# Seven adaLN units of the own stage as dot products on VectorE, with the stage's jobs in a new order

## The chip, the cores and the metric

The kernel runs on the 8 cores of one Trainium2 chip, the same program on each with its own part of the data. The metric is the device time in microseconds of the slowest core. Engines are named as in the profile: PE is TensorE's matmul (PEld its weight load), DVE is VectorE, ACT is ScalarE, POOL is GpSimd, SP is SyncE, which here only issues DMAs. All are queues in order: what waits holds back what stands behind it on its engine.

## The reference, cut to what matters

One layer of a diffusion backbone. 2048 latent tokens are modulated by `c`, 256 context tokens by `c_ctx`; both need six vectors of 1024 (shift, scale and gate, twice) from one product with a 1024 x 6144 matrix:

```python
def adaln_params(cond, ada_w, ada_b):
    mod = jax.nn.silu(cond) @ ada_w + ada_b
    return jnp.split(mod, N_MOD, axis=-1)

def block(x, cond, ...):
    sh1, sc1, g1, sh2, sc2, g2 = adaln_params(cond, ada_w, ada_b)
    h = modulate(rms_norm(x, n1), sh1, sc1)
    out, k, v, s_f, s_b = mixer(h, ...)      # gated linear attention beside softmax attention
    x = x + g1[:, None, :] * out
    h = modulate(rms_norm(x, n2), sh2, sc2)
    x = x + g2[:, None, :] * swiglu(h, w1, w3, w2)
```

Every core computes all of `mod` for both conditions. Only `sh1` and `sc1` are needed before the mixer; the other four come into use after the attention.

## The kernel before, in words

The program has four stages, each a block of five instruction streams, with a barrier between them: shared projections (keys and values of all tokens, 0 to 351 us on the profiled core), the **own stage** (352 to 503 us: gated linear attention and the queries for the core's own 256 latent and 32 context rows), attention (to about 650 us), and output projection with FFN.

The matrix `ada_w` is cut in 24 units of 256 columns, 1 MB each. Units 0 to 7 (`sh1`, `sc1`) are done in the shared stage. Units 8 to 23 are done in the own stage, on PE: `ada(n)` (L1583) multiplies the two columns of silu(c), 128x2 for each of 8 chunks, with the unit's 128x256 chunks in f32, which the profile shows as 16 matmuls. The result is a row of 2x256 in PSUM. ACT copies it out (`row`, L1294), and a `fold` (L1572) on PE transposes it back in four small matmuls to columns on partitions. After the last fold DVE adds the bias for all sixteen units at once (L1411, the last work of the stage) and forms the modulation factors (L289).

Beside these units the stage has a list of jobs, `OWN_ORDER`, written out by hand (`own_order`, L97). Every engine runs through the same list and does its part of each job, so the list is the order of each queue:

- `split i`: ACT copies a weight unit (`w_hi`, L220), DVE takes the remainder (`w_lo`, L226). The parts go into a ring of two slots. Group 3 and 4 are query weights, group 2 the output gate's.
- `own i m`: PE multiplies row tile m (three tiles: two latent, one context) with split i, 24 matmuls (L80 to L82); ACT evicts, for groups 3 and 4 into one of two slots `qrow`.
- `inc m`, `turn m`, `add m`: the cumulated gates (PE L1458, three exponentials on ACT L1228), the scaled queries and keys on DVE (L1316, L1319) with PE's transpositions (L1476, L1480), and the chunk states (PE L1491, L1497), whose operand `ke` comes from POOL (L1424). POOL's whole stream begins with a wait for seven constants that SP loads in this stage (L1200).
- `ctxa n`, `ctxb n`: the context's gates and state contributions: PE L1525, ACT's exponential L1269, DVE's `cke` (L1357), PE L1537. `states`: the chain of 32 small DVE operations over the chunk states (L1342, L1348).
- `q kv m`: norm and rotation of a query tile: 9 or so DVE operations from L1385 to L1407, with a power on POOL (L1445) in the middle. `pairs`, `out m`, `mix m`: the intra-chunk part (DVE L1330), the output with its norm (DVE L1368 to L1378, POOL L1434) and its transposition.

Units travel through three slots of 1 MB (`slot_of`, `load_unit` L171): unit k of the stage takes slot k mod 3, and SP, in order, issues its load when the slot's previous unit has been used up (PE's product for an adaLN unit, `w_lo` for a weight unit). The first waits of SP in the stage are followed by the seven constants (L1200), 1.4 MB, behind them the next units.

Of the kernel before, what the change touches and what calls it, by code (L numbers as in the profile page):

```python
# [15 lines left out]
P = 128  # L16
# [21 lines left out]
HD = 64  # L38
# [15 lines left out]
ADA_FIRST = 2 * D_MODEL // UNIT  # L54
W_A = KV + L2
# [41 lines left out]
def own_order():  # L97

    order = [("split", 3), ("ada",), ("inc", 0), ("own", 3, 0), ("turn", 0), ("split", 2), ("ada",), ("inc", 1), ("own", 3, 1), ("add", 0), ("ada",), ("turn", 1), ("inc", 2),
             ("own", 2, 0), ("add", 1), ("scan", 0), ("turn", 2), ("ada",), ("ctxa", 0), ("own", 2, 1), ("states", 0), ("q", 0, 0), ("ada",), ("ctxb", 0), ("ctxa", 1),  # L100
             ("own", 2, 2), ("pairs", 0), ("ada",), ("ctxb", 1), ("own", 3, 2), ("silu", 0), ("split", 4), ("ctxa", 2), ("ada",), ("q", 0, 1), ("out", 0), ("ctxb", 2),
             ("ctxa", 3), ("pairs", 1), ("own", 4, 0), ("ada",), ("q", 0, 2), ("ctxb", 3), ("mix", 0), ("out", 1), ("own", 4, 1), ("pairs", 2), ("ada",), ("q", 1, 0),
             ("mix", 1), ("own", 4, 2), ("out", 2), ("ada",), ("q", 1, 1), ("mix", 2), ("ada",), ("ada",), ("q", 1, 2), ("ada",), ("ada",), ("ada",), ("ada",)]
    full, n = [], ADA_FIRST
# [6 lines left out]
    assert n == N_ADA  # L111
    full.append(("fold", N_ADA - 1))
    return full
# [5 lines left out]
OWN_UNITS = [("in", 4 + job[1]) if job[0] == "split" else ("ada", job[1]) for job in OWN_ORDER if job[0] in ("split", "ada")]  # L119
# [14 lines left out]
SPLIT_UNITS = [u for u in UNITS if u[0] != "ada"]  # L134
# [36 lines left out]
def load_unit(sp, g, n):  # L171
# [40 lines left out]
def ring_at(g, u, part):  # L212
    return part[:, (OWN_SPLITS.index(u[1] - 4) if u[0] == "in" else LATE_NO[u]) % W_RING, 0:unit_size(u)]
# [124 lines left out]
def shared_projections(nc, g):  # L338
# [3 lines left out]
    with ExitStack() as stack:  # L342
# [139 lines left out]
        with nc.Block() as block:  # L482

            @block.sync
            def _(sp):
# [65 lines left out]
                for n in range(STAGES):  # L551
                    load_unit(sp, g, AT[FIRST_OWN] + n)
                for par in range(2):
# [7 lines left out]
            def _(act):  # L561
# [6 lines left out]
                act.wait_ge(s.c_silu, 1)  # L568
# [1839 lines left out]
```

## Time and profile before

| | us |
|---|---|
| median of 3 runs (lowest, highest) | 957.12 (956.69, 958.85) |
| the profiled execution | 952.8 |
| its span, slowest core (core 2) | 950.4 |
| spans of the 8 cores | 930.7 to 950.4 |
| own stage on core 2, first to last barrier | 352 to 503 |

The profile comes from one execution, taken on the slowest core. Its page gives busy time by engine and the costliest groups; the trace behind it answers for a window, a line or an engine. In a timeline the number in brackets is how long the engine stood idle before the instruction, with the instruction that released it. A window's row gives length, then busy time of PE, PEld, DVE, ACT and POOL with their instructions, the granted TensorE clock as a share of full speed, the DMA engines' mean busy share and the GB/s that they moved.

### The profile page before, as it was taken

To read this page: it belongs to the slowest core of one execution; us is meant where nothing else is said; L and a number is where in the kernel's file an instruction comes from. 1 tells how busy PE (TensorE), PEld (TensorE's weight loads), DVE (VectorE), ACT (ScalarE), POOL (GpSimd) and SP (SyncE) were. 2 spreads that over 40 slices of the span, in tenths; PEclk is the share of its full clock that TensorE was granted. 3 is DMA by queue.
4 is the path that set the end of the run, shared out by engine and by line. 5 is a ranking of instruction groups with operands and counts; after the bars stand their busy time and mean duration, and the time that the engine had idled before them with its cause. 6 is when DMAs were issued, how large, how long until landed. Compare 5 with 4: busy or idle time off the path is not lost. (4 is left out here: it accounts for less than half of the span.)

```text
span 950.4 us, 15518 instructions; the slowest of 8 cores (930.7 to 950.4 us)
## 1 busy us (share of the span) xinstructions
PE 811.5 (85%) x5052; PEld 698.7 (74%) x5052; DVE 482.7 (51%) x821; ACT 404.6 (43%) x673; POOL 226.2 (24%) x211
## 2 busy tenths in 40 slices
PE   1739999989997788999994799992979999998995
PEld 0538888888887676677743577772969999998995
DVE  2663357887776743165422546626344444434433
ACT  2674566444433442214102377783353434423331
POOL 2033345454431000005210278791000000000000
PEclk9959999999999879799995699995868999997997
DMA  8981368555345309133347500002414444534441
GB/s 252 333 259 56 101 174 234 173 173 174 100 144 147 100 17 300 45 116 129 112 144 239 209 1 1 1 1 68 160 45 137 174 146 165 173 110 122 153 153 50
DMA packets 44749, 128.07 MB, mean 135 GB/s; under 512 B 6176, under 2 KB 27264, under 8 KB 36096
## 3 DMA queue, kind: packets, MB, share of 16 engines
q1 hardware_dynamic: 42512, 126.32, 41.7%
q10 hardware_dynamic: 1840, 0.66, 0.3%
q8 instruction: 43, 0.70, 0.3%
q14 instruction: 34, 0.28, 0.1%
q0 software_dynamic: 320, 0.10, 0.1%
HBM read 117.11 MB, written 9.96 MB: 134 GB/s over the span
## 5 line engine op out<-in xcount | busy, mean ns | idle before, releaser
L226 DVE TENSOR_TENSOR w_lo<-stage,w_hi 128x2048 fp32r<-128x2048 f32 (+1 forms) x43 | 87.7, 2044 | 73.4 <-ACT w_hi L220 73.4
L220 ACT ACTIVATE w_hi<-stage 128x2048 fp32r<-128x2048 f32 (+1 forms) x43 | 73.7, 1718 | 113.0 <-PE f_p L82 109.5
L80 PE MATMUL f_p<-f_h_hi,w_hi 128*128 128x288 f32 x352 | 108.1, 307 | 3.8 <-DVE f_h_lo L2042 3.4
L81 PE MATMUL f_p<-f_h_lo,w_hi 128*128 128x288 f32 x352 | 107.6, 306 | 0.0
L82 PE MATMUL f_p<-f_h_hi,w_lo 128*128 128x288 f32 x352 | 107.3, 305 | 0.0
L1695 POOL TENSOR_TENSOR t_tlo<-t_prob,t_thi 128x1024 fp32r<-128x1024 f32 (+1 forms) x38 | 87.3, 2315 | 70.9 <-ACT t_thi L1736 70.9
L80 PEld LDWEIGHTS f_p<-f_h_hi,w_hi 128*128 128x128 f32 x352 | 70.3, 200 | 5.8 <-issue 5.8
L2074 POOL TENSOR_TENSOR f_rs<-f_ms,neg_half 128x1 f32<-128x1 f32 (+1 forms) x6 | 3.2, 548 | 293.3 <-DVE f_ms L2019 293.3
L82 PEld LDWEIGHTS f_p<-f_h_hi,w_lo 128*128 128x128 f32 x352 | 70.6, 201 | 0.0
L81 PEld LDWEIGHTS f_p<-f_h_lo,w_hi 128*128 128x128 f32 x352 | 70.6, 200 | 0.0
L80 PE MATMUL f_p<-f_gated_hi,w_hi 128*128 128x288 f32 x176 | 54.1, 307 | 4.6 <-DVE w_lo L226 4.6
L81 PE MATMUL f_p<-f_gated_lo,w_hi 128*128 128x288 f32 x176 | 53.6, 305 | 0.0
L82 PE MATMUL f_p<-f_gated_hi,w_lo 128*128 128x288 f32 x176 | 53.5, 304 | 0.0
L1583 PE MATMUL b_p<-stage,cond_silu 128*2 128x256 f32 x192 | 50.3, 423 | 2.4 <-PEq L2229 1.5
L1734 ACT ACTIVATE t_prob<-t_ps 128x1024 f32<-128x1024 f32 (+1 forms) x38 | 37.7, 993 | 26.1 <-PE t_ps L1882 24.7
L1757 DVE TENSOR_REDUCE t_mx<-t_pm 128x1 f32<-128x512 f32 x48 | 32.4, 688 | 31.2 <-PE t_pm L1832 30.6
L984 POOL TENSOR_TENSOR a_km<-a_kqn,a_cs 128x64 f32<-128x64 f32 x36 | 22.0, 630 | 108.4 <-DVE a_kqn L848 108.4
L1736 ACT ACTIVATE t_thi<-t_prob 128x1024 fp32r<-128x1024 f32 (+1 forms) x38 | 39.0, 1027 | 3.5
L1062 PE MATMUL a_p_mo<-a_ke,a_xm 128*128 128x256 f32 x168 | 40.2, 391 | 0.0
L1583 PEld LDWEIGHTS b_p<-stage,cond_silu 128*2 128x2 f32 x192 | 16.9, 92 | 31.2 <-issue 12.9
L80 PE MATMUL a_p_a<-a_sh_hi,a_h_hi 128*128 128x288 f32 x128 | 39.1, 306 | 0.3 <-DVE a_kvl L804 0.3
L2052 DVE TENSOR_TENSOR f_gated<-f_silu,f_p 128x288 f32<-128x288 f32 x22 | 10.0, 455 | 56.6 <-PE f_p L82 56.6
(386 smaller groups left out, 2295.3 us busy)
## 6 DMA issues: line engine op xcount, KB each, us to landing
stage<-up_units SPq DMA_DIRECT2D x22, 1024.0 KB, 4.9
stage<-ada_units SPq DMA_DIRECT2D x14, 1024.0 KB, 6.1
stage<-down_units SPq DMA_DIRECT2D x16, 704.0 KB, 4.4
a_xs<-x_rows SPq DMA_DIRECT2D x18, 512.0 KB, 4.8
a_x<-x_tiles SPq DMA_DIRECT2D x18, 512.0 KB, 4.6
a_xm<-x_rows SPq DMA_DIRECT2D x14, 512.0 KB, 5.0
first_units<-ada_units SPq DMA_DIRECT2D x6, 1024.0 KB, 23.3
keys_d<-a_kst SPq DMA_DIRECT2D x18, 256.0 KB, 4.0
```

The costliest lines, as they stand in the source:

```text
L80: pe.matmul(out, ah, bh, start=first, stop=False, skip_group_check=skip)
L81: pe.matmul(out, ah, bl, start=False, stop=False, skip_group_check=skip)
L82: return pe.matmul(out, al, bh, start=False, stop=last, skip_group_check=skip)
L220: act.activation(ring_at(g, u, g.w_hi), staged(g, u), ACT.Copy).then_inc(g.s.w_hi, 1)
L226: dve.tensor_tensor(ring_at(g, u, g.w_lo), staged(g, u), ring_at(g, u, g.w_hi).bitcast(F32), ALU.subtract).then_inc(g.s.w_lo, 1)
L984: last = pool.tensor_tensor(to[:, :, e, :], a[:, :, 1 - e, :], b[:, :, e, :], ALU.mult)
L1062: last = pe.matmul(summed(k), xm[:, n % 2, k * P:(k + 1) * P], flat(ke[:, :, :]), start=n % 2 == 1 and k % 2 == 0, stop=n % 2 == 0, skip_g ...
L1583: last = pe.matmul(row_bank(n), g.cond_silu[:, k, :], staged(g, ("ada", n))[:, k * UNIT:(k + 1) * UNIT], start=k == 0, stop=k == KC - 1)
L1695: pool.tensor_tensor(tlo[:, n % RING, :, 0:w], prob[:, n % RING, :, 0:w], thi[:, n % RING, :, 0:w].bitcast(F32), ALU.subtract).then_inc(s. ...
L1734: act.activation(prob[:, n % RING, :, 0:w], p_s[n % 2][:, :].rearrange("p (i q) -> p i q", i=2)[:, :, 0:w], ACT.Exp).then_inc(s.p_exp, 1)
L1736: act.activation(thi[:, n % RING, :, 0:w], prob[:, n % RING, :, 0:w], ACT.Copy).then_inc(s.p_hi, 1)
L1757: dve.tensor_reduce(mx[:, v % 2, h, c:c + 1], bank[:, :], AX.X, ALU.max).then_inc(s.piece_max, 1)
```

## The change

Units 17 to 23 leave PE. Their part of the matrix is stored transposed (`dots_units`: outputs on partitions, the 1024 inputs along the free dimension, two halves of 128 outputs in a unit). DVE forms each output as a dot product: for each half and each of the two conditions one `scalar_tensor_tensor` over 128x1024 with an accumulator that goes straight into `mod`. That makes 14 `dot` jobs of two instructions. The other operand, silu(c) for both conditions, must stand on every partition: ACT stores it to DRAM in the first stage, SP loads it in the own stage as a broadcast to 128 partitions (1 MB). It lies in the second slot of the weight ring, and the throw-away products in the second slot of the low ring; so the stage's weight splits have one slot, and a split waits for the last product with the split before it. `qrow` gets a third slot. Units 8 to 16 stay on PE. The bias addition is divided: DVE adds it to the dotted columns first, then to those of PE.

The new list moves jobs, too: `own 3 2` ahead of `split 2`, adaLN units 9 and 10 behind add 0 and turn 2, and dots in between, the last four at the end.

```diff
+DOTS_FROM = 17
+N_DOTS = N_ADA - DOTS_FROM
 def own_order():
-    order = [("split", 3), ("ada",), ("inc", 0), ("own", 3, 0), ("turn", 0), ("split", 2), ("ada",), ("inc", 1), ("own", 3, 1), ("add", 0), ("ada",), ("turn", 1), ("inc", 2),
-             ("own", 2, 0), ("add", 1), ("scan", 0), ("turn", 2), ("ada",), ("ctxa", 0), ("own", 2, 1), ("states", 0), ("q", 0, 0), ("ada",), ("ctxb", 0), ("ctxa", 1),
-             ("own", 2, 2), ("pairs", 0), ("ada",), ("ctxb", 1), ("own", 3, 2), ("silu", 0), ("split", 4), ("ctxa", 2), ("ada",), ("q", 0, 1), ("out", 0), ("ctxb", 2),
-             ("ctxa", 3), ("pairs", 1), ("own", 4, 0), ("ada",), ("q", 0, 2), ("ctxb", 3), ("mix", 0), ("out", 1), ("own", 4, 1), ("pairs", 2), ("ada",), ("q", 1, 0),
-             ("mix", 1), ("own", 4, 2), ("out", 2), ("ada",), ("q", 1, 1), ("mix", 2), ("ada",), ("ada",), ("q", 1, 2), ("ada",), ("ada",), ("ada",), ("ada",)]
+    order = [("split", 3), ("ada",), ("inc", 0), ("own", 3, 0), ("turn", 0), ("dot",), ("inc", 1), ("own", 3, 1), ("add", 0), ("ada",), ("dot",), ("turn", 1), ("inc", 2),
+             ("own", 3, 2), ("split", 2), ("add", 1), ("scan", 0), ("dot",), ("turn", 2), ("ada",), ("ctxa", 0), ("dot",), ("own", 2, 0), ("states", 0), ("q", 0, 0), ("ctxb", 0),
+             ("ctxa", 1), ("own", 2, 1), ("pairs", 0), ("ada",), ("ctxb", 1), ("own", 2, 2), ("silu", 0), ("split", 4), ("ctxa", 2), ("dot",), ("q", 0, 1), ("out", 0), ("ctxb", 2),
+             ("ada",), ("ctxa", 3), ("pairs", 1), ("dot",), ("own", 4, 0), ("q", 0, 2), ("ctxb", 3), ("mix", 0), ("out", 1), ("own", 4, 1), ("dot",), ("pairs", 2), ("ada",), ("q", 1, 0),
+             ("mix", 1), ("own", 4, 2), ("dot",), ("out", 2), ("ada",), ("q", 1, 1), ("dot",), ("mix", 2), ("ada",), ("q", 1, 2), ("dot",), ("ada",), ("dot",), ("dot",), ("dot",), ("dot",)]
...
+        elif name == "dot":
+            full.append(("dot", dots // 2, dots % 2))
+            dots += 1
...
 def load_unit(sp, g, n):
+        elif kind == "dots":
+            sp.wait_ge(s.dots, 2 * number + 2)
...
 def ring_free(eng, g, u):
-        if at >= W_RING:
-            eng.wait_ge(g.s.own, 2 * (N_OWN + 1) + OWN_GROUPS[(OWN_SPLITS[at - W_RING], N_OWN)] + 1)
+        if at:
+            eng.wait_ge(g.s.own, 2 * (N_OWN + 1) + OWN_GROUPS[(OWN_SPLITS[at - 1], N_OWN)] + 1)
...
+                act.dma_start(g.cond_d, g.cond_silu[:, :, :].rearrange("p k c -> p (k c)")).then_inc(s.cond_out, 16)
...
+        c_rows = g.ring_raw[:, 1, :].rearrange("p (k c) -> p k c", c=2)
+        products = g.ring_raw[:, W_RING + 1, :].rearrange("p (b k) -> p b k", b=2)
...
                 for dst, src in ((ind[:, :], g.c_ind), (first[0:DK], ...), (first[DK:P], ...)):
                     sp.dma_start(dst, src).then_inc(s.own_first, 16)
+                sp.dma_start(g.ring_raw[:, 1, :], g.cond_d.rearrange("p k -> (p k)").unsqueeze(0).to_broadcast([P, 2 * D_MODEL])).then_inc(s.rows_in, 16)
                 for n in (STAGES + 1, STAGES + 2):
                     load_unit(sp, g, AT[FIRST_OWN] + n)
                 load(ctx_sum[:, :, :, :], g.c_ctx_sum)
...
-                        need(act, s.qn, j - 1)
-                        act.activation(qrow[:, j % 2]...).then_inc(s.own_out, 1)
+                        need(act, s.qn, j - 2)
+                        act.activation(qrow[:, j % 3]...).then_inc(s.own_out, 1)
...
+                def dot(i, b):
+                    u, n = ("dots", i), 2 * (DOTS_FROM + i) + b
+                    if b == 0:
+                        unit_arrived(dve, g, u)
+                        dve.wait_ge(s.rows_in, 16)
+                    need(dve, s.dots, 2 * i + b - 1)
+                    w = staged(g, u)[:, b * D_MODEL:(b + 1) * D_MODEL]
+                    for c, to in enumerate((products[:, b], w)):
+                        last = dve.scalar_tensor_tensor(to, w, 1.0, c_rows[:, :, c], ALU.mult, ALU.mult, accum_out=g.mod[:, n, c:c + 1])
+                    last.then_inc(s.dots, 1)
...
+                dve.wait_ge(s.dots, 2 * N_DOTS)
+                dotted = slice(2 * DOTS_FROM, 2 * N_ADA)
+                dve.tensor_tensor(g.mod[:, dotted, :], g.mod[:, dotted, :], bc(g.ada_b[:, dotted], 2, 2), ALU.add).then_inc(s.mod, 1)
+                dve.wait_ge(s.ada_fold, DOTS_FROM)
```

## Rows read from the trace of the kernel before

**Rows 1.** The page's first line.

```profile
span 950.4 us, 15518 instructions; the slowest of 8 cores (930.7 to 950.4 us)
```

**Rows 2.** Windows: the own stage, and a stretch of its head.

```profile
core 2: us, PE busy (x) PEld busy (x) DVE busy (x) ACT busy (x) POOL busy (x), PEclk, DMA share, GB/s
353.00:503.00 150.00, 141.76 (x849) 93.91 (x848) 58.91 (x129) 36.77 (x69) 26.68 (x26) 0.92 0.41 137
370.00:381.00 11.00, 8.51 (x61) 7.99 (x60) 1.29 (x2) 2.84 (x8) 2.62 (x2) 0.92 0.82 279
```

**Rows 3.** Timeline of PE: start, length, instructions, [idle before <-releaser].

```profile
352.84 6.57 PE L1583 MATMUL b_p<-stage,cond_silu 128*2 128x256 f32 x16 [1.53 <-PEq L2229]
366.47 3.61 PE L1583 MATMUL b_p<-stage,cond_silu 128*2 128x256 f32 x16 [0.91 <-DMA stage<-ada_units]
377.23 1.68 PE L1491 MATMUL b_p<-v_rows,b_ke 64*128 64x128 f32 x16 [2.49 <-POOL b_ke L1424]
381.16 6.07 PE L1583 MATMUL b_p<-stage,cond_silu 128*2 128x256 f32 x16
387.16 0.65 PE L1476 MATMUL b_p<-ident,b_qt 128*128 128x128 f32 x4
391.78 1.71 PE L1491 MATMUL b_p<-v_rows,b_ke 64*128 64x128 f32 x16
396.48 1.08 PE L1476 MATMUL b_p<-ident,b_qt 128*128 128x128 f32 x4 [0.56 <-ACT b_states L1258]
...
424.31 1.16 PE L1537 MATMUL b_p<-v_rows,b_kt 128*128 128x128 f32 x8
```

**Rows 4.** Timeline of POOL, its first work in the own stage.

```profile
375.82 1.26 POOL L1424 TENSOR_TENSOR b_ke<-k_rows,b_rest 128x512 f32<-128x512 f32 x1 [67.44 <-DMA b_gla_g<-gla_gain]
```

**Rows 5.** Timeline of SP's issues, and the unit loads' time to landing (L184).

```profile
358.40 1.42 SPq L184 DMA_DIRECT2D stage<-ada_units  x2
...
364.15 0.46 SPq L1200 DMA_DIRECT2D b_gla_g<-gla_gain  x1
...
DMA to landing us min/median/max: 4.7/5.7/26.3
```

**Rows 6.** Groups by line: xcount | busy us, mean ns | idle before.

```profile
L814 DVE SCALAR_TENSOR_TENSOR a_ke_run<-a_ke_run,a_masks,a_ex 128x256 f32<-128x256 f32 x14 | 21.4, 1529 | 1.5
...
L931 DVE SCALAR_TENSOR_TENSOR a_x<-a_acc,factor,a_x 128x256 f32<-128x256 f32 x16 | 6.9, 481 | 0.6 <-DVE a_acc L780 0.2
...
L1348 DVE SCALAR_TENSOR_TENSOR b_states<-b_states,b_decay 64x128 f32<-64x128 f32 x24 | 6.9, 348 | 0.4
...
L658 ACT ACTIVATION_READ_ACCUMULATOR a_xs<-a_xs 128x1 f32 x18 | 3.4, 187 | 0.0
```

**Rows 7.** Timeline of DVE in the own stage.

```profile
378.00 0.69 DVE L1316 TENSOR_TENSOR b_qt<-qs,b_grow 128x512 f32<-128x512 f32 x1 [8.09 <-ACT b_grow L1228]
...
407.68 0.88 DVE L1357 SCALAR_TENSOR_TENSOR b_kt<-b_grow,b_ctx_mask,k_rows 128x256 f32<-128x256 f32 x2 [9.24 <-ACT b_grow L1269]
...
422.97 0.87 DVE L1357 SCALAR_TENSOR_TENSOR b_kt<-b_grow,b_ctx_mask,k_rows 128x256 f32<-128x256 f32 x2
...
432.80 2.88 DVE L226 TENSOR_TENSOR w_lo<-b_extra_stage,w_hi 128x2048 fp32r<-128x2048 f32 x1 [6.54 <-ACT w_hi L220]
...
437.88 0.41 DVE L1385 TENSOR_REDUCE b_qss<-b_rest 128x4 f32<-128x256 f32 x1
...
442.96 0.68 DVE L1368 TENSOR_REDUCE b_oss<-b_fall 128x4 f32<-128x512 f32 x1
...
446.92 0.87 DVE L1357 SCALAR_TENSOR_TENSOR b_kt<-b_grow,b_ctx_mask,k_rows 128x256 f32<-128x256 f32 x2
...
449.47 0.42 DVE L1385 TENSOR_REDUCE b_qss<-b_rest 128x4 f32<-128x256 f32 x1 [0.48 <-ACT b_rest L1301]
...
501.19 0.23 DVE L1411 TENSOR_TENSOR mod<-b_p,ada_b 128x64 f32<-128x64 f32 x1 [11.72 <-PE b_p L1572]
```

**Rows 8.** Timeline of ACT, its copy of the third split.

```profile
430.81 1.89 ACT L220 ACTIVATE w_hi<-b_extra_stage 128x2048 fp32r<-128x2048 f32 x1
```

More of the change, by code:

```diff
@@ L108, in own_order @@
             n += 1
+        elif name == "dot":
+            full.append(("dot", dots // 2, dots % 2))
+            dots += 1
         else:
             full.append((name, *args))
-    assert n == N_ADA
-    full.append(("fold", N_ADA - 1))
+    assert n == DOTS_FROM and dots == 2 * N_DOTS
+    full.append(("fold", DOTS_FROM - 1))
     return full
@@ L118 @@
 OWN_SPLITS = [job[1] for job in OWN_ORDER if job[0] == "split"]
-OWN_UNITS = [("in", 4 + job[1]) if job[0] == "split" else ("ada", job[1]) for job in OWN_ORDER if job[0] in ("split", "ada")]
+OWN_UNITS = [{"split": ("in", 4 + job[1]), "ada": ("ada", job[1]), "dot": ("dots", job[1])}[job[0]] for job in OWN_ORDER if job[0] in ("split", "ada") or job[0] == "dot" and job[2] == 0]
 TAIL_UNITS = [("in", 4), ("in", 5)]
@@ L133 @@
 SHARED = 5
-SPLIT_UNITS = [u for u in UNITS if u[0] != "ada"]
+SPLIT_UNITS = [u for u in UNITS if u[0] not in ("ada", "dots")]
 SPLIT_UNITS[SHARED:SHARED] = TAIL_UNITS
@@ L212, in ring_at @@
 def ring_at(g, u, part):
[L213 removed]
+    return part[:, 0 if u[0] == "in" else LATE_NO[u] % W_RING, 0:unit_size(u)]
 def ring_high(act, g, u):
@@ L1164, in own_rows @@
         qs, sg = g.qs, g.sg
-        qrow = sb("qrow", [P, 2, G4, HD])
+        qrow = sb("qrow", [P, 3, G4, HD])
         grow, fall, rest = (sb(n, [P, GH, 2, DK]) for n in ("grow", "fall", "rest"))
@@ L1237, in own @@
                         j = q_no(i - 3, m)
-                        need(act, s.qn, j - 1)
-                        act.activation(qrow[:, j % 2].rearrange("p h d -> p (h d)"), src, ACT.Copy).then_inc(s.own_out, 1)
+                        need(act, s.qn, j - 2)
+                        act.activation(qrow[:, j % 3].rearrange("p h d -> p (h d)"), src, ACT.Copy).then_inc(s.own_out, 1)
                 def silu(_):
@@ L1407, in q @@
                     dve.tensor_tensor(to[:, :, 1, :], rot[:, :, :], to[:, :, 0, :].bitcast(F32), ALU.subtract).then_inc(s.q_low, 1)
-                run({"split": split, "turn": turn, "pairs": pairs, "states": scan, "ctxa": ctx, "ctxb": ctx_sums, "out": out, "q": q})
-                dve.wait_ge(s.ada_fold, N_ADA)
-                dve.tensor_tensor(g.mod[:, 2 * ADA_FIRST:2 * N_ADA, :], p_mod.rearrange("p (j c) -> p j c", c=2), bc(g.ada_b[:, 2 * ADA_FIRST:2 * N_ADA], 2, 2), ALU.add).then_inc(s.mod, 1)
-                dve.wait_ge(s.mod, ADA_FIRST + 1)
+                def dot(i, b):
[8 more added lines that the diff above has]
+                    last.then_inc(s.dots, 1)
+                run({"split": split, "dot": dot, "turn": turn, "pairs": pairs, "states": scan, "ctxa": ctx, "ctxb": ctx_sums, "out": out, "q": q})
+                dve.wait_ge(s.dots, 2 * N_DOTS)
+                dotted = slice(2 * DOTS_FROM, 2 * N_ADA)
+                dve.tensor_tensor(g.mod[:, dotted, :], g.mod[:, dotted, :], bc(g.ada_b[:, dotted], 2, 2), ALU.add).then_inc(s.mod, 1)
+                dve.wait_ge(s.ada_fold, DOTS_FROM)
+                dve.tensor_tensor(g.mod[:, 2 * ADA_FIRST:2 * DOTS_FROM, :], p_mod.rearrange("p (j c) -> p j c", c=2), bc(g.ada_b[:, 2 * ADA_FIRST:2 * DOTS_FROM], 2, 2), ALU.add).then_inc(s.mod, 1)
+                dve.wait_ge(s.mod, ADA_FIRST + 2)
                 modulation(dve, g, 1, g.n_gain[:, 1, :])
@@ L2173, in semaphores_of_all_parts @@
     s.ada_done, s.ada_fold, s.ada_hi, s.ada_lo, s.ada_out, s.down, s.factor, s.mod, s.out_y, s.own, s.states_out = new("ada_done ada_fold ada_hi ada_lo ada_out down factor mod out_y own states_out")
-    s.up, s.w_hi, s.w_lo, s.y_out = new("up w_hi w_lo y_out")
+    s.up, s.w_hi, s.w_lo, s.y_out, s.dots = new("up w_hi w_lo y_out dots")
     s.staged = new(" ".join(f"staged{n}" for n in range(ADA_FIRST)))
@@ L2245, in build_program @@
     g.c_ctx_sum, g.c_ctx_mask = i["c_ctx_sum"], i["c_ctx_mask"]
-    g.units = {"ada": i["ada_units"], "in": i["in_units"], "again": i["in_units"][2:4], "lr": i["lr_unit"], "out": i["out_units"], "up": i["up_units"], "down": i["down_units"]}
+    g.units = {"ada": i["ada_units"], "dots": i["dots_units"], "in": i["in_units"], "again": i["in_units"][2:4], "lr": i["lr_unit"], "out": i["out_units"], "up": i["up_units"], "down": i["down_units"]}
     g.y_T, g.new_k, g.new_v, g.new_f, g.new_b = (o[n] for n in OUTPUTS)
+    g.cond_d = nc.dram_tensor("cond_d", (P, KC * 2), F32, kind="Internal").ap()
     g.keys_d = nc.dram_tensor("keys_d", (KVH, 2, P, KEYS * P), F32, kind="Internal").ap()
```

19 lines of the change are left out of this document (11 added, 8 removed).

## The prediction

> **What bounds the kernel now.** I read three things in this order. First the span and the engines' busy time in the own stage [rows 1, 2]: of the stage's 150 us PE is busy 141.8, DVE 58.9 and POOL 26.7. By that count the stage belongs to PE, and DVE has 91 us to spare. Secondly the order of time on PE [rows 3]: one adaLN unit costs about 3.5 us in row 366.47 (3.61 to the end of its last matmul) and 6.0 to 6.6 within 4 us of a standstill of some length (rows 352.84, 381.16). I call these the fast and the slow price. Thirdly the waits that the timelines show beside instructions, because a mean over 150 us hides what a queue does in order: PE stood 2.5 us for POOL at 377.23 [rows 3], POOL itself had stood since its start for the last constant [rows 4], and DVE's idle time lies in gaps that another engine ends, 8.1 us at 378.00 and 9.2 us at 407.68 [rows 7]. The end of the stage is PE's: DVE's last addition waited 11.7 us for the last fold (row 501.19) [rows 7].
>
> I count time from PE's first adaLN product (352.84), t below. Before, the last addition into `mod` starts at t = 148.3.
>
> **What leaves PE.** Seven units at the fast price: 7 x 3.5 = 24.5 us, and a little for their folds. That would be the whole answer if PE still set the end. It doesn't, so I follow the chain that does.
>
> **Price of a dot.** Each of the 14 `dot` jobs is two scalar_tensor_tensor of 128x1024 f32 with an accumulator. No row shows that. The nearest are the same operation on 128x256 (481 ns) and 64x128 (348 ns) [rows 6]: 133 ns for 128 elements, 1.04 ns each, so 481 + 768 x 1.04 = 1.28 us. Two make 2.6 us, and I take that. Lower end 2.4 (back to back, a pair of 256-element ones took 0.87 to 0.88 rather than 2 x 0.48 [rows 7], so ends overlap by 0.1 and more). Upper end: reading out an accumulator costs ScalarE a separate 187 ns [rows 6], so 2 x 1.47 = 3.0; far above it, the same 256-element operation took 1529 ns at L814 beside other work [rows 6], three times as long, which bounds a dot beside a busy POOL at about 8 us. I stay at 2.6 because POOL runs only 26.7 of 150 us [rows 2].
>
> The Trainium skill (VectorE: DVE Perf Modes, Two Vector instructions with no wait between them) says that an operation which writes out its accumulator is two instructions, the main one and a read. By that a dot would be nearer to 3.0 than to 2.6 and the sum below 5 us larger; the trace agrees for ScalarE alone.
>
> **The head: add 0 is late.** In the new order adaLN unit 9 and split 2 come after add 0, so PE is there some 4 us earlier: before it stood ready at 377.23 - 2.49 = 374.7, t = 21.9, and without unit 9 (3.5) and its DMA wait (0.9) it is ready at t = 17.5. But add 0 needs POOL's first `ke`, which waits for all seven constants [rows 4]. SP issues them after two units, up to 364.6 [rows 5], and they land only at 375.8. New in front of them is the broadcast of silu(c): 1.05 MB on the same queue. The queue moved 279 GB/s in this stretch [rows 2], so it costs 0 to 3.8 us; I take 2.5, because SP issues it before 358.4, where it waits anyway, and part of it falls in that gap. So add 0 starts at t = 24.4 + 2.5 = 26.9, and PE stands 9 us instead of 2.5. Unit 9, moved behind it, is not hidden in this hole. The dots (0,0) and (0,1) are: they lie in DVE's 8.1 us of idle time, longer now, and cost nothing (at worst 5.2 us if that gap were filled).
>
> **From there to the second scan input.** Add 0 and fold took 377.23 to 381.16: 3.9, t = 30.8. Unit 9 after 9 us of standing at the slow price, 6.0: 36.8. Then turn 1, inc 2 and one own group, the same three as 387.16 to 391.78: 4.6, t = 41.5. Now the single slot for the value weights bites: split 2 may overwrite it only when own (3,2) is done. ACT evicts (0.5 with the hop) and copies (1.9 [rows 8]): 43.9. DVE subtracts, 2.3: 46.2. The dot (1,0) stands before turn 2 on DVE: 2.6, t = 48.8, and 0.7 for `qt`. PE, done with add 1 and scan some 4 us earlier, transposes at 49.6; before it was there at 396.48, t = 43.6. From that transposition to the first `cke` both orders hold the same list (turn 2, fold, one adaLN unit, gates, exp): 396.48 to 407.68, 11.2, so 60.8. After it `cke` 0.8 and dot (1,1) 2.6: 64.2. States, q (0,0) and the second `cke` follow as before, 408.47 to 423.84: 15.4, t = 79.6. PE needs that `cke` for ctxb 1, and it has only units 10 and 11 to fill the time, so it waits; from ctxb 1 (before 424.31) over an own group, silu and ACT's copy to DVE's third split (432.80) is 8.5: t = 0.2 + 79.6 + 8.5 = 88.3. Before it was 80.0. PE has seven units fewer in all, two of them before this point, and is 8.3 us later.
>
> **The tail: DVE is the bound.** From here DVE has no gap that the work in front of it leaves, only POOL's short answers, which the rows below include. Its list: split 2.9 (row 432.80); five q jobs at 5.08 (437.88 to 442.96), 25.4; three out jobs at 3.96 (442.96 to 446.92), 11.9; twice `cke` and pairs, 446.92 to 449.47 less the 0.48 of waiting, 4.1; six dots, 15.6. Sum 59.9, t = 148.2. That is already where the stage ended. Now unit dots 5 goes into the slot of dots 4, whose second half has just been read, so SP issues its load only here: 0.3 + 5.0 (landing 4.7 at least, 5.7 median [rows 5]): 153.5. Four dots, 10.4: 163.9. The added bias 0.3: 164.2 in place of 148.3, **+15.9 us**. PE needed 76.9 us from ctxb 1 (424.31) to the last addition and now has five units less there, 17.5: with 59 us it ends near t = 140. The twelve dots on this path cost 31 us, seven units on PE gave 25, and the rest is the head and the load.
>
> **Edits taken at nothing.** The third `qrow` slot loosens a wait and PE is not waiting for it afterwards (0 to -1). ACT's store of silu(c) is one issue more at the kernel's start (at most the 0.46 of an issue [rows 5]). The attention and what follows begin with the barrier and move as a whole.
>
> **Against its own execution.** The profiled run is 952.8 us for a span of 950.4 [rows 1]; 952.8 + 15.9 = 968.7. The median of the runs is 4.3 higher, 957.1, so I forecast 973.0. My forecast's own ends: dots of 2.4 (-2.4), no delay of the constants (-2.5), unit 9 at the fast price (-2.5), the load at 4.7 (-0.3): 965. Dots of 3.0 (+4.8), constants 3.8 (+1.3), one dot beside POOL (+3): 982.
>
> **Rivals.**
> *The accumulating form runs at half speed.* Then an element costs 2.08 ns, a dot 2 x (1.28 + 1024 x 1.04 ns) = 4.7, and twelve of them on the path add 25: 998. For: the form has three streams, two f32 sources and the accumulator. Against: 481 ns for 256 elements [rows 6], but that row has no accumulator. Chance 0.10. The Trainium skill (Vector Engine (DVE) Microarchitecture Reference, Points that are easy to get wrong) has it as a rule for this operation with two sources that are not bf16; the row without an accumulator contradicts it, none shows the other.
>
> *PE still sets the end (faster).* All dots fall into DVE's 91 idle us and the stage is PE's 150 - 24.5: 957.1 - 24.5 = 933. Place: DVE's queue behind the third split. It decides if DVE's list there (60 + 5 + 10 us) ends before PE's 59. For: the busy times [rows 2]. Against: in the trace DVE runs nearly without a gap from 432.80 on already, and a queue in order cannot move its later dots into its earlier gaps. Chance 0.10.
>
> *The constants come in time.* If the broadcast displaced nothing and the constants landed when PE reaches add 0, add 0 would start at 17.5 instead of 26.9 and the head win 9.4 us: 964, still slower. Against: they landed at t = 23.0, over 5 us after the new need, even without the broadcast [rows 3, 4]. Chance 0.08.
>
> **How the numbers follow.** Forecast 0.72, half speed 0.10, PE 0.10, constants 0.08. Range 960 to 985: it leaves out half speed and PE, 0.20, and reaches past the forecast's own ends (965 to 982) for the third rival and for the median's spread. 0.2% (1.9 us) is about what a measurement of this kernel can tell from no change. Faster 0.11 (the second rival and a little), same 0.03 (between it and the third), slower 0.86.
>
> **What would show it.** In the changed profile: dots of 1.28 us each; POOL's first `ke` near t = 25.5 with PE standing some 9 us until its product; PE waiting for DVE before turn 2 (4 us) and before ctxb 1 (about 6); DVE without long gaps from t = 88; a gap of 5 us before the last four dots that a load ends; PE idle some 20 us at the stage's end; the stage 16 us longer and the others unchanged. I am wrong if dots take 2 us and more, if DVE has gaps in the tail that PE ends, or if PE's last fold is what the last addition waits for.

## The result, and the profile after

The changed kernel takes **986.21 us** (median of 4 runs, 984.88 to 987.28) against 956.90 us (4 runs, 954.25 to 958.85) for the kernel before: ratio **1.0315, 95% interval 1.0283 to 1.0346**. It is slower, as forecast, but by 29.3 us and not by 15.9; 986.2 lies 1.2 us above the top of the range.

The first lines of the page and two windows of its slowest core, core 3, answer to [rows 1, 2]. In the windows the columns are busy time (instructions) of each engine, the granted clock as a share of full speed, DMA share and GB/s:

```profile
span 982.8 us, 15287 instructions; the slowest of 8 cores (963.0 to 982.8 us)
...
355.00:505.00 150.00, 116.22 (x693) 85.06 (x694) 76.92 (x155) 33.94 (x61) 25.89 (x26) 0.81 0.38 129
372.00:383.00 11.00, 0.83 (x4) 0.86 (x5) 2.86 (x7) 0.83 (x2) 1.26 (x1) 0.60 0.78 281
```

In a window as long as the old stage PE is busy 116 us instead of 142, and DVE 77 instead of 59. PE lost its work and the stage grew all the same. The mean granted clock over the 150 us fell from 0.92 to 0.81. The second row is the stretch of the head in which PE waits: it is busy for 0.83 us of 11.

The slowest core alone is a poor scale here, because the cores differ. So for every core I took the time from its entry into the own stage to its entry into the attention, and so on. Means over the 8 cores, us:

| stage | before | after | difference | slowest core, before (2) | after (3) |
|---|---|---|---|---|---|
| shared | 352.6 | 352.5 | -0.1 | 352.8 | 355.0 |
| own | 146.3 (143.3 to 150.2) | 173.1 (169.3 to 177.5) | **+26.8** | 150.2 | 173.6 |
| attention | 151.9 | 155.9 | **+4.0** | 154.7 | 158.5 |
| output and FFN | 289.6 | 291.0 | +1.4 | 292.6 | 295.7 |

In some of the profiled executions below, part of the cores ran the whole own stage at a lower granted clock (it stayed at 0.81 where the others reached 1.00); where a length is given for certain cores only, these are left out.

Now the timelines of core 3, with t counted from PE's first product at 354.96. In them the operand `cke` is the tile `b_kt` of L1369, and L1430 is a dot. PE, beside [rows 3] (start, length, instructions, idle before and who ended it):

```profile
382.17 3.06 PE L1518 MATMUL b_p<-v_rows,b_ke 64*128 64x128 f32 x16 [10.74 <-POOL b_ke L1451]
...
405.72 1.09 PE L1503 MATMUL b_p<-ident,b_qt 128*128 128x128 f32 x4 [3.50 <-DVE b_qt L1328]
435.21 2.05 PE L1564 MATMUL b_p<-v_rows,b_kt 128*128 128x128 f32 x8 [6.20 <-DVE b_kt L1369]
...
508.23 0.57 PE L1599 MATMUL b_p<-ident,b_ada_row 2*128 2x2 f32 x4 [0.67 <-ACT b_ada_row L1306]
```

Add 0 starts at t = 27.2 after 10.7 us of standing and takes 3.06 instead of 1.68; PE waits 3.5 us for `qt` of turn 2 and 6.2 us for the second `cke`. The last fold is at 508.2, 18 us ahead of the stage's last additions. POOL, beside [rows 4], names what held add 0, the last constant as before:

```profile
380.76 1.26 POOL L1451 TENSOR_TENSOR b_ke<-k_rows,b_rest 128x512 f32<-128x512 f32 x1 [69.98 <-DMA b_gla_g<-gla_gain]
```

And DVE, beside [rows 7]:

```profile
445.80 2.89 DVE L233 TENSOR_TENSOR w_lo<-b_extra_stage,w_hi 128x2048 fp32r<-128x2048 f32 x1 [7.74 <-ACT w_hi L227]
448.61 2.34 DVE L1369 SCALAR_TENSOR_TENSOR b_kt<-b_grow,b_ctx_mask,k_rows 128x256 f32<-128x256 f32 x2
450.88 1.74 DVE L1430 SCALAR_TENSOR_TENSOR b_ring_raw<-stage,b_ring_raw 128x1024 f32<-128x1024 f32 x1
...
497.47 1.21 DVE L1430 SCALAR_TENSOR_TENSOR b_ring_raw<-b_extra_stage,b_ring_raw 128x1024 f32<-128x1024 f32 x1
498.61 0.08 DVE L1430 DVE_READ_ACCUMULATOR b_ring_raw<-b_extra_stage,b_ring_raw 128x1 f32 x1
498.61 1.22 DVE L1430 SCALAR_TENSOR_TENSOR b_extra_stage<-b_extra_stage,b_ring_raw 128x1024 f32<-128x1024 f32 x1
...
503.70 0.42 DVE L1397 TENSOR_REDUCE b_qss<-b_rest 128x4 f32<-128x256 f32 x1 [3.87 <-ACT b_rest L1313]
...
516.93 1.23 DVE L1430 SCALAR_TENSOR_TENSOR b_ring_raw<-b_extra_stage,b_ring_raw 128x1024 f32<-128x1024 f32 x1 [5.76 <-DMA b_extra_stage<-dots_units]
...
526.39 0.20 DVE L1438 TENSOR_TENSOR mod<-b_p,ada_b 128x36 f32<-128x36 f32 x1
```

The third split comes at t = 90.8. From there DVE's list runs to 511.2, with one gap of 3.87 us that I had not foreseen (q(1,2) waits for ACT) and, before the last four dots, the 5.76 us for the load that I had. A dot is two operations that start 1.15 us apart.

The 3.87 us gap has a cause further back, in another queue. SP's issues, PE at unit 15, and ACT in that stretch:

```profile
487.80 0.33 SPq L191 DMA_DIRECT2D b_extra_stage<-dots_units  x1
488.21 1.49 SPq L191 DMA_DIRECT2D stage<-ada_units  x2
511.24 0.33 SPq L191 DMA_DIRECT2D b_extra_stage<-dots_units  x1
```

```profile
497.84 4.93 PE L1610 MATMUL b_p<-stage,cond_silu 128*2 128x256 f32 x16 [5.05 <-DMA stage<-ada_units]
```

```profile
489.45 0.37 ACT L1306 ACTIVATE b_ada_row<-b_p 2x256 f32<-2x256 f32 x1 [3.42 <-PE b_p L1610]
489.73 0.40 ACT L1313 ACTIVATE b_rest<-b_qrow 128x256 f32<-128x256 f32 x1
...
502.93 0.37 ACT L1306 ACTIVATE b_ada_row<-b_p 2x256 f32<-2x256 f32 x1 [9.76 <-PE b_p L1610]
503.21 0.40 ACT L1313 ACTIVATE b_rest<-b_qrow 128x256 f32<-128x256 f32 x1
```

SP could issue the dots-4 load only when dot (3,1) was done with the slot, at 487.7. The load of adaLN unit 15 stood behind it in SP's queue, although its own slot had been free since PE's unit 13 (to 478.7). The load of unit 16 came next, but it waited for PE's unit 14 as well (to 489.3). So unit 15 was late on PE, its row was late on ACT, and the square of q(1,2), next on ACT, was late for DVE.

### The profile page after: what moved, and what is told of

The parts are those of the page before. It is cut to its first block and busy times, and to the rows that moved or that the text cites. A ratio compares the mean times of both kernels' runs of the same rounds, so it can differ in the third digit from the quotient of the medians.

```text
span 982.8 us, 15287 instructions; the slowest of 8 cores (963.0 to 982.8 us)
## 1 busy us (share of the span) xinstructions
PE 789.6 (80%) x4912; PEld 692.8 (70%) x4912; DVE 515.1 (52%) x878; ACT 401.8 (41%) x666; POOL 226.3 (23%) x211
## 5 line engine op out<-in xcount | busy, mean ns | idle before, releaser
L233 DVE TENSOR_TENSOR w_lo<-stage,w_hi 128x2048 fp32r<-128x2048 f32 (+1 forms) x44 | 90.0, 2050 | 79.1 <-ACT w_hi L227 79.1
L82 PEld LDWEIGHTS f_p<-f_h_hi,w_hi 128*128 128x128 f32 x352 | 72.5, 206 | 5.8 <-issue 5.8
L83 PEld LDWEIGHTS f_p<-f_h_lo,w_hi 128*128 128x128 f32 x352 | 72.8, 207 | 0.0
L84 PEld LDWEIGHTS f_p<-f_h_hi,w_lo 128*128 128x128 f32 x352 | 72.7, 206 | 0.0
L1784 DVE TENSOR_REDUCE t_mx<-t_pm 128x1 f32<-128x512 f32 x48 | 32.5, 689 | 30.2 <-PE t_pm L1859 29.6
L1610 PE MATMUL b_p<-stage,cond_silu 128*2 128x256 f32 x144 | 42.6, 463 | 6.6 <-DMA stage<-ada_units 5.1
L82 PEld LDWEIGHTS f_p<-f_gated_hi,w_hi 128*128 128x128 f32 x176 | 35.2, 200 | 4.8 <-issue 4.8
```

The costliest lines, as they stand in the source:

```text
L82: pe.matmul(out, ah, bh, start=first, stop=False, skip_group_check=skip)
L83: pe.matmul(out, ah, bl, start=False, stop=False, skip_group_check=skip)
L84: return pe.matmul(out, al, bh, start=False, stop=last, skip_group_check=skip)
L233: dve.tensor_tensor(ring_at(g, u, g.w_lo), staged(g, u), ring_at(g, u, g.w_hi).bitcast(F32), ALU.subtract).then_inc(g.s.w_lo, 1)
L1610: last = pe.matmul(row_bank(n), g.cond_silu[:, k, :], staged(g, ("ada", n))[:, k * UNIT:(k + 1) * UNIT], start=k == 0, stop=k == KC - 1)
L1784: dve.tensor_reduce(mx[:, v % 2, h, c:c + 1], bank[:, :], AX.X, ALU.max).then_inc(s.piece_max, 1)
```

## Experiments

In the expectations, theory A is a serial chain: the head through POOL's `ke` and the value weights' single slot, then DVE's list with the waits in it. B says that 28 products are more than DVE can take, in any order. C says that PE's slow price behind its standstills is what was paid. These runs were made on other chips, on which the time of the kernel before scattered by several per cent, so I compare stage lengths and give ratios with their intervals. The lengths of the kernel before and of the changed kernel are those of the table above.

**GpSimd's wait moved.** POOL's whole stream waits at its start for seven constants, but `ke` reads none of them. The wait goes to the head of POOL's part of the first q job.

```diff
-                pool.wait_ge(s.own_const, 16 * 7)
...
+                    if j == 0:
+                        pool.wait_ge(s.own_const, 16 * 7)
```

> The changed kernel, with POOL's wait for the seven constants moved from the front of its stream to its first q job, the first that reads one. Theory A (one serial chain through the head sets when DVE's last stretch begins): add 0 starts when PE gets there, near t = 18 instead of 27.2, and the last addition into mod comes 9 to 13 us earlier than its 171: 973 to 977 us. Theory B (the 28 products are more than DVE can take, the head is covered): an earlier head only lengthens DVE's idle time, 983 to 987. Theory C (PE's standstills cost by the slow price of the matmuls behind them): one standstill less is worth 3 to 4 us, 982.

Measured: own stage 159.7 us in the mean (158.1 to 162.0) instead of 173.1, **-13.4**, a little more than A expected and far from B and C. Ratio to before 1.010 [0.988, 1.032], which settles nothing about the time. On all eight cores PE's add 0 now takes 1.71 us, with no wait in front of it, as on core 0:

```profile
370.84 1.71 PE L1518 MATMUL b_p<-v_rows,b_ke 64*128 64x128 f32 x16
```

**The dots without their products.**

```diff
-                    for c, to in enumerate((products[:, b], w)):
-                        last = dve.scalar_tensor_tensor(to, w, 1.0, c_rows[:, :, c], ...)
+                    last = dve.memset(g.mod[:, n, :], 0.0)
```

> The changed kernel without its 28 products: each dot job writes two zeros a partition into mod, so a part of mod is left out; loads, waits, order and ring stay. Theory A: twelve products' jobs of 2.29 us and some contention leave the chain, but the head and the order stay: 15 to 20 us less, 966 to 971, still slower than before although PE has seven units fewer. Theory B: the stage is PE's again with 25 us less work: 930 to 940. Theory C: PE's standstills behind DVE go and with them 10 to 15 us, 971 to 976.

The kernel leaves the seven units' part of `mod` at zero. Measured: own stage 154.8 (150.4 to 159.5), **-18.3**, within A's range, but still 8.5 us longer than before's 146.3, with seven units less on PE and only 14 short writes new on DVE. B alone cannot explain that.

**The kernel before with GpSimd's wait moved.**

> The kernel before with the same move of POOL's wait. Theory A: add 0 loses its 2.5 us of standing, and the unit of 6.0 us behind it gets the fast price: 3 to 5 us less, 952 to 954. Theory B: PE sets the end either way and only the 2.5 us of standing can go: 954 to 955. Theory C: as A.

Measured: own stage 144.7 instead of 146.3, ratio 0.992 [0.983, 1.001]. The wait that costs 13.4 us in the changed kernel costs some 1.6 in the old one, less than A's 3 to 5, and the time cannot be told from before: the change made the wait dear.

**The new order alone.** Before's code, its ring of two slots and all sixteen units on PE, in the changed kernel's order; the third query-row buffer comes along.

```diff
-    order = [("split", 3), ("ada",), ("inc", 0), ("own", 3, 0), ("turn", 0), ("split", 2), ("ada",), ("inc", 1), ...
+    order = [("split", 3), ("ada",), ("inc", 0), ("own", 3, 0), ("turn", 0), ("ada",), ("inc", 1), ...
```

> The kernel before with the new order of jobs and nothing else of the change: where a pair of dots began, TensorE does that adaLN unit, the second dot of the pair is left out, and the third query-row buffer comes along because the order needs it. All sixteen units are on TensorE, VectorE does no dot product. Theory A: the head's chain is the order's own (first decay on GpSimd behind seven constants, value-weight split later), so the stage is longer than before although VectorE has nothing new: 148 to 156 us against 146 in the mean of the cores, time 958 to 968. Theory B: the products do all the harm, so the order alone gives 145 to 147 and a time within 0.3% of before. Theory C: TensorE again has units to fill its standstills with, so 145 to 148.

In the head PE does an adaLN unit where the first dots stood. Measured: own stage 150.6 in the mean, +4.3, as A expected; ratio 1.003 [0.999, 1.008]. The mean hides two kinds of cores, and here C comes in. PE at add 0, core 3 and then core 4:

```profile
375.60 3.07 PE L1492 MATMUL b_p<-v_rows,b_ke 64*128 64x128 f32 x16 [3.51 <-POOL b_ke L1425]
```

```profile
377.45 1.68 PE L1492 MATMUL b_p<-v_rows,b_ke 64*128 64x128 f32 x16 [1.51 <-POOL b_ke L1425]
```

Five cores waited 3.5 to 7.5 us for POOL; add 0 then took 3.06, and their own stages took 153.2 to 153.9. Three waited 0.3 to 2.7, add 0 took 1.68, and the stages took 143.1 to 147.8. Core 3 waited 2 us more than core 4 and its stage is 10.4 us longer. From 370 to 395 us core 3 was granted 0.79, core 4 1.00:

```profile
core 3: us, PE busy (x) PEld busy (x) DVE busy (x) ACT busy (x) POOL busy (x), PEclk, DMA share, GB/s
370.00:395.00 25.00, 21.07 (x129) 16.77 (x127) 3.44 (x4) 8.95 (x17) 2.52 (x2) 0.79 0.31 110
```

```profile
core 4: us, PE busy (x) PEld busy (x) DVE busy (x) ACT busy (x) POOL busy (x), PEclk, DMA share, GB/s
370.00:395.00 25.00, 23.07 (x162) 18.04 (x161) 5.48 (x6) 10.14 (x20) 3.29 (x3) 1.00 0.39 140
```

PE's idle time over the whole stage differs by only 2.0 us between the two cores (8.5 and 6.5); the other 8.4 us are PE's own work, which took longer. So A and C are not rivals: the chain makes the standstill, and the work behind it, in part at the lower of the two clock levels (1.2 GHz instead of 2.4), makes it dear. That is a reading of eight cores of one execution; no run set the standstill alone.

**One dot moved in the tail.** Dot (4,1) directly behind dot (4,0).

```diff
-  ... ("q", 1, 1), ("dot",), ("mix", 2), ("ada",), ("q", 1, 2), ("dot",), ("ada",), ("dot",), ...
+  ... ("q", 1, 1), ("dot",), ("dot",), ("mix", 2), ("ada",), ("q", 1, 2), ("ada",), ("dot",), ...
```

> The changed kernel with one job moved: the second half of the dots-4 unit, dot (4,1), comes directly behind dot (4,0), ahead of mix 2, the fifteenth adaLN unit and q(1,2), so that the slot of the last unit is free, and its load issued, some 15 us sooner. Theory A (a serial chain: a chain through the head, then VectorE's list and the waits in it): the 5.8 us that VectorE stands before the dots of the last load go, and up to 4 us before q(1,2) may go or stay; own stage 163 to 168 us instead of 173 in the mean of the cores, time some 978 us. Theory B (28 products are more than VectorE can take, whatever the order): no work is removed, own stage 172 to 174. Theory C (the slow price of TensorE's work behind its standstills is what was paid): TensorE's jobs keep their order, so 172 to 174 too.

Measured: own stage 163.5 (161.5 to 165.8), **-9.6**, within A's range; ratio 1.018 [1.004, 1.033]. On its core 3 the load's gap is gone and the one before q(1,2) shrank from 3.87 to 0.44, together 9.2 us:

```profile
498.59 0.42 DVE L1399 TENSOR_REDUCE b_qss<-b_rest 128x4 f32<-128x256 f32 x1 [0.44 <-ACT b_rest L1315]
...
503.68 1.22 DVE L1432 SCALAR_TENSOR_TENSOR b_ring_raw<-b_extra_stage,b_ring_raw 128x1024 f32<-128x1024 f32 x1
...
513.14 0.20 DVE L1440 TENSOR_TENSOR mod<-b_p,ada_b 128x36 f32<-128x36 f32 x1
```

No work was taken out. Counted from PE's first product of the stage, SP issues the last load at 147.0 us instead of 156.3. Unit 15's load is no earlier (133.1 and 133.3); the moved dot, 2.3 us, now lies in the wait for it.

**Seven dots in another order.** The same seven units as dots, GpSimd's wait moved, and the dots put where DVE waited anyway:

```diff
-... ("turn", 0), ("dot",), ("inc", 1), ("own", 3, 1), ("add", 0), ("ada",), ("dot",), ("turn", 1), ...
+... ("turn", 0), ("dot",), ("dot",), ("inc", 1), ("dot",), ("own", 3, 1), ("add", 0), ("turn", 1), ("inc", 2), ("dot",), ("dot",), ("own", 3, 2), ("dot",), ("split", 2), ...
...
-... ("mix", 2), ("ada",), ("q", 1, 2), ("dot",), ("ada",), ("dot",), ("dot",), ("dot",), ("dot",)]
+... ("q", 1, 1), ("mix", 2), ("q", 1, 2), ("ada",), ("ada",)]
```

> The changed kernel, still with seven units as dot products, with GpSimd's wait moved to its first query job and another order of jobs: the first three pairs of dots stand in the first third, where VectorE waits for TensorE and GpSimd anyway, a dot or two between any two jobs on which others wait, no dot in the last eight jobs, and TensorE's last two units at the end. Theory A: what cost was the order and not the amount, so the own stage falls below that of before: 126 to 133 us against 146, time 940 to 948 if the attention stays 4 us longer. Theory B: VectorE has 35 us more than it can take beside its chain: 155 us or more, and a time above that of before. Theory C: TensorE has seven units fewer and stands more, its clock falls lower: 145 to 155.

Measured: own stage **130.5** (125.3 to 134.8), 42.6 below the changed kernel and 15.8 below before; 932.36 us against 958.36, ratio 0.976 [0.956, 0.995]. The stage is within A's range, the time below its 940 to 948. B falls: DVE does the same 28 products, 92.5 us busy of 132. What is left of the old trouble stands in its DVE timeline:

```profile
370.31 1.51 DVE L1432 SCALAR_TENSOR_TENSOR b_ring_raw<-b_extra_stage,b_ring_raw 128x1024 f32<-128x1024 f32 x1 [6.74 <-DMA b_ring_raw<-cond_d]
...
482.97 0.19 DVE L1440 TENSOR_TENSOR mod<-b_p,ada_b 128x36 f32<-128x36 f32 x1
```

The first dots wait for the broadcast rows of silu(c), and turn 1 waits behind them: on this core PE then stood 8.1 us for `qt`.

**That order alone**, with GpSimd's wait where the change has it.

> The changed kernel with the other order of jobs alone: seven units as dots, GpSimd's wait for the seven constants where the change has it, the transfers as the change has them. Theory A: the wait for the constants costs about the 13 us in this order too that it cost in the change's order, own stage 141 to 146 us against 130.5 without the wait and 173 in the change's order; time about that of before plus the attention's 3 to 4 us, 955 to 963. Rival: in the other order the dots fill VectorE while GpSimd waits, so the wait costs little: 130 to 136 us.

Measured: 140.5 on cores 2 and 3 (138.7, 142.3), just below A's range; 949.70 us, ratio 0.984 [0.980, 0.987], below A's 955 to 963. So the rival falls: the wait costs some 10 us here too, and the order alone is worth 33 (173.1 to 140.5). These two cores and the eight of the run above are of different chips, so both figures are rough.

**The rows sent first.** The broadcast goes right behind the triangles; the store of silu(c) goes from ACT's queue to SP's.

```diff
                 sp.dma_start(tri[:, :, :], g.c_tri).then_inc(s.own_tri, 16)
+                sp.dma_start(g.ring_raw[:, 1, :], g.cond_d....to_broadcast(...)).then_inc(s.rows_in, 16)
                 load_unit(sp, g, AT[FIRST_OWN] + STAGES)
```

> The variant with seven units as dots in the new order, with two moves of transfers beside it: the rows of silu(c) are broadcast right behind the load of the triangles, ahead of the third weight unit, and the store of silu(c) to device memory goes out on SyncE's queue, late in the shared stage, instead of on ScalarE's. Theory A for the own stage (the first dots wait for the rows, which land 15 us after their issue among three megabytes of other loads, and the turn of tile 1 waits behind those dots): the first dot starts some 7 us sooner, own stage 123 to 128 us instead of 130.5 in the mean of the cores. Rival: the transfers share 16 engines that are busy throughout, so what comes sooner for the rows comes later for the units of the next dots: 129 to 132. For the attention: if ScalarE's own earlier transfer is what makes its cache loads late, 152 to 153.5 us and the first cache product 13 to 14 us after the start; if not, 155.5 to 157 and 16 to 17 us.

Measured: own stage 128.3 on cores 2 and 3, between the two expectations; 939.22 against 965.64 us, ratio 0.972 [0.967, 0.977]. On core 3 the first dot starts 12.4 us after PE's first product instead of 17.8, without a wait for the rows, but PE then stood 3.5 us for the load of its second adaLN unit: part of the gain moved to the next load, as the rival said. (Core 2 has no such wait, but PE there still stood 5.2 us for `qt` of turn 1.) The attention stayed at 156.4 on these cores (157.0 on all), so ACT's store is not what lengthens it.

**Five dots.** As the variant above, but with 11 units on PE and 5 as dots in an order of its own.

> As the variant before it in this call, but with five units as dots and eleven on TensorE, in an order of its own. Theory A (a serial chain with work of VectorE and TensorE to be balanced around it): VectorE has 9 us less, TensorE 7 to 8 us more, own stage 1 to 4 us shorter than with seven, 120 to 126 us. Rival (TensorE at a slow clock behind its standstills is the longer side): equal or longer, 126 to 132.

Measured: own stage 124.4 on cores 0 to 3 (122.1 to 126.2), 3.9 below seven dots, as A expected; 942.75 us, ratio 0.975 [0.971, 0.978]. In time it can't be told from seven.

**What lengthens the attention.** PE's first cache product waits for DVE's parts of the cache, and these for four loads of 64 KB, which ACT issues while SP issues eight megabytes of keys and values. Its start, core by core from the attention's first load, in the mean: 13.0 us before, 16.5 after. The last of the four loads took 9.6 us to land before and 12.4 after, in the mean of the cores. Four causes were tried. First PE's standstill at the stage's end: before with 15 useless memsets on DVE ahead of the last addition, 15 x 1.79 = 26.9 us.

> The kernel before with fifteen memsets of 1.34 us on DVE between the last fold and the last addition, so that all engines but DVE stand 20 us before the attention, as PE does in the changed kernel. It asks for the 4 us by which the attention itself is longer after the change. If the standstill does it: attention 155 to 157 us on the mean of the cores and 957 + 20 + 4 = 981. If not (the cores' arriving together, or what the stage leaves in the queues): attention 151 to 153 and 976 to 978.

Measured: attention 152.3, as without the pause (151.9). The time, 988.25 us (ratio 1.029 [1.015, 1.044]), lies above both expectations, as a memset took 1.79 us with its wait and not 1.34; the median of before on that chip was 962.75. Then the addresses of keys and values:

```diff
-    g.cond_d = nc.dram_tensor("cond_d", ...)
     g.keys_d = nc.dram_tensor("keys_d", ...)
     g.vals_d = nc.dram_tensor("vals_d", ...)
+    g.cond_d = nc.dram_tensor("cond_d", ...)
```

> The variant with GpSimd's wait moved to its first query job, and beside that the small device-memory buffer for silu(c) is set up behind the buffers for keys and values instead of ahead of them, so that these lie at the addresses that they have in the kernel before. If the addresses lengthen the attention: 152 to 153 us in the mean of the cores and TensorE's first cache product some 13.6 us after its start. If they do not: 155.5 to 156.5 us and 16 to 17 us. Own stage as in the variant without it, 158 to 161 us.

The kernel that ran was, unlike what this says, the changed kernel itself with that one edit, GpSimd's wait not moved. Its own stage, 174.0 (173.0 without cores 4 and 5), is therefore to be compared with 173.1; its attention is 156.0 against 155.9. The addresses are not it. The third was ACT's store (above). The fourth is the race itself. SP issues the four loads as its first of the attention; these lines, with `act` for `sp`, leave ACT's stream:

```diff
+                for n in range(2):
+                    sp.dma_start(flat(ckr[:, n]), g.cache_k[n * P:(n + 1) * P, :]).then_inc(s.cache_in, 16)
+                    sp.dma_start(flat(cvr[:, n]), g.cache_v[n * P:(n + 1) * P, :]).then_inc(s.cache_in, 16)
```

> The variant with seven dots in the new order and the rows of silu(c) sent first, and beside that the attention's four cache loads of 64 KB issued by SyncE ahead of its key and value loads instead of by ScalarE beside them. Theory D (the cache loads race the eight megabytes of keys and values on the same transfer engines, and what comes late in that race sets TensorE's first cache product): the first cache product comes 8 to 11 us after the attention's start instead of 16 to 18, and the attention is 150 to 153 us on cores at an undisturbed clock instead of 156. Rival E (something else of the changed kernel lengthens the attention): the first cache product sooner, but the attention still 155 to 157, as the keys and values, which now come 2 us later, or the clock set it.

> The kernel before with the same move of the cache loads and nothing else. Theory D: the first cache product 8 to 11 us after the start instead of 13 to 14, the attention as long as in the variant above within 1 us, 150 to 152 instead of 152; time 0 to 2 us below before. Rival E: the attention at 152 as before or longer, and some 4 us shorter than in the variant above.

Measured: attention **147.8** (146.0 to 149.9) in the first, **149.0** (144.8 to 151.0) in the second; first cache product after 5.9 and 6.8 us. The four loads now land after 1.7 to 3.8 us and 1.7 to 4.4. All of this is better than theory D expected; E falls. PE there, for the changed kernel, then the two runs (core 3, 2, 6):

```profile
547.51 1.94 PE L1888 MATMUL t_pm<-ident,t_ckp 128*128 128x128 f32 x8 [17.21 <-DVE t_vals L1807]
```

```profile
486.98 1.94 PE L1891 MATMUL t_pm<-ident,t_ckp 128*128 128x128 f32 x8 [5.10 <-DVE t_vals L1810]
```

```profile
510.89 1.94 PE L1861 MATMUL t_pm<-ident,t_ckp 128*128 128x128 f32 x8 [4.83 <-DVE t_vals L1780]
```

With the race gone the attention of the two kinds of kernel differs by 1.2 us only, the changed kind's being the shorter, so the 4 us are the race's. Why it goes worse in the changed kind is open. The first of the two has the lowest ratio of all that ran: **932.43 us against 964.27, ratio 0.966 [0.961, 0.971]**. The second's total, 964.64 us, gives no verdict: its own stage, which the edit doesn't touch, ran from 150 to 166 us.

## Why the prediction was right in direction and 13 us short

**What held.** DVE became the bound of the tail, PE's last fold was long done. The head came close to what was worked out: add 0 at t = 27.2 (26.9), PE's wait before turn 2 3.5 us (4), before ctxb 1 6.2 (6), first `cke` at 61.6 (60.8), end of the second at 80.1 (79.6). In part that is luck: in between, the second split was done at 47.6 instead of 46.2, and quicker dots gave some of it back. The gap before the last dots was 5.8 us (5.3), with SP's issue just behind dot (4,1). The rival of constants in time missed its condition, the one of PE setting the end lost in this order. PE's own end, forecast near t = 140, came at 153.8, since in the tail PE in its turn waited for loads and for DVE.

**The price of a dot was too high, which helped me.** It is 2.29 us, not 2.6: twelve on the path, 3.7 us less. That was luck; without it the forecast would have been some 17 us short. The rival of half speed falls with it: 1.22 us for 1024 elements with the accumulator, where it needed 2.3 for each of the two operations. The Trainium skill (Vector Engine (DVE) Microarchitecture Reference, Points that are easy to get wrong) has half throughput as a rule for two sources that are not bf16; this measurement differs from it, and it decides here. The Trainium skill (VectorE: DVE Perf Modes, Two Vector instructions with no wait between them) makes an operation with an accumulator output two instructions, and the trace agrees: the read is an instruction of its own. It takes 0.08 us, and the next operation has started beside it.

**Steps that failed, in order of the path** (core 3; forecast, measured). The largest are a wait for ACT in the tail that I put at nothing (3.87 us) and an attention that I took as unchanged (4.0 us):
- *From the second `cke` to the third split*, 8.7 against 10.7 us (t = 79.6 to 88.3; 80.1 to 90.8). I had taken the list from a stretch where PE had not stood (granted 1.00). Behind a standstill of 6.2 us it was granted 0.79 in the mean from 434 to 446 us, and ctxb 1 took 2.05 instead of 1.16. I had used the slow price for adaLN units alone. In the head the same showed in add 0, 3.06 us.
- *The tail list*, 59.9 against 65.4 us (445.80 to 511.16). Its six dots took 14.3 us instead of 15.6, though the first of them needed 2.8. Against that: 3.87 us before q(1,2) and another wait of 0.54; 1.5 us in the `cke` pair (2.34 instead of 0.87). The remaining 0.8 is spread over the other jobs. The 3.87 us is the step that I missed altogether, and one of my signs of being wrong, a gap in DVE's tail that PE ends, here by way of ACT: I followed SP's queue for the last load only, not for the units that stood behind dots 4's in it. The slow pair runs beside POOL's work (first row, core 3). The kernel before has the same slow pair at the same place, beside the same three POOL operations (431.04 to 436.81 there; second row, core 2), so it could have been read; I priced the job from a quick pair further on (446.92):

```profile
444.04 5.77 POOL L1456 TENSOR_TENSOR sg<-sg,b_gla_g 128x512 f32<-128x512 f32 x3 [12.88 <-ACT sg L1255]
```

```profile
435.61 2.35 DVE L1357 SCALAR_TENSOR_TENSOR b_kt<-b_grow,b_ctx_mask,k_rows 128x256 f32<-128x256 f32 x2
```

  The Trainium skill (SBUF — State Buffer, SBUF: two separate sides) says that an operation of DVE with two inputs in SBUF and one of GpSimd that reads SBUF exclude each other. The rows agree: of the three POOL operations the third, which starts during DVE's subtraction (446.50), took 3.31 us and the others 1.3. But I did not take POOL's work away to test it.
- *The attention moves as a whole.* It did not: +4.0 us in the mean, from the race of the cache loads.
- *The base.* I worked on core 2, whose own stage was the longest before (150.2, mean 146.3). What made it long, its waits at the head (2.5 us for POOL, where the four shortest stages had under 1), the others got too, 8.7 us and more: they rose to 169 to 178. The mean rose by 26.8, while the slowest core of each run differs by 23.4.

From slowest core to slowest core the sum is: own stage +23.4 (forecast 15.9), attention +3.8, shared stage +2.2, FFN +3.1, together 32.5; the profiled execution of before was 4 us faster than its median, that of after 1 us, which leaves 29. Apart from ACT's one store in the shared stage, neither that stage nor the FFN was touched. Their means moved by -0.1 and +1.4, so these 5 us are mostly a different slowest core. In the FFN core 3 was granted 0.86, before's core 2 0.88; I have not traced it further.

**What the forecast's account missed in kind.** I concluded that twelve dots cost 31 us on the path where seven units give 25. That is true of this order only. With POOL's wait moved and the dots placed in DVE's gaps the own stage, with the same dots, is 15.8 us shorter than before. My statement that a queue in order cannot move its later dots into its earlier gaps was right; it said that the order was the thing to change.

## What to carry to other kernels

When work moves to an engine with idle time, list that engine's gaps and ask which of the moved jobs stand, in its own queue, ahead of a gap's end; the busy sum alone does not tell. Follow every in-order queue past the wait that you know to what stands behind it, the load queue above all: here one load held the next, and 4 us came out on an engine three hops away. A wait at the head of a stream is worth pushing down to its first real need: here it cost 13 and 10 us in two orders of jobs, and under 2 in the old one. A small load that ends a stage's first wait should not race megabytes on another queue.

## What the runs showed of the hardware

- An f32 multiply of two SBUF operands with accumulation takes 1.22 us for 128x1024, successive ones start 1.15 us apart, and the accumulator's read-out costs 0.08 us beside the next.
- On two cores of one execution, two microseconds more of standing in front of add 0 (3.51 against 1.51) went with a mean granted clock of 0.79 instead of 1.00 from 370 to 395 us, and with a stage 10 us longer.
- Four loads of 64 KB issued beside eight megabytes on another queue landed after 5.3 to 14.2 us in the changed kernel (all cores; median 7.8); issued ahead of them on the same queue, after 1.7 to 3.8 (median 2.5).
